# A projection stage that takes its input already transposed and applies the RMS norm's roots after the products

**Profiler page.** The page is one execution under the profiler, slowest core; times in us unless marked ns, Lnnn a source line. Parts: engine busy times, 40 slices in busy tenths (PEclk is TensorE's granted clock), DMA queues, the critical chain, the costliest instruction groups (busy, mean ns, idle before and its releaser), DMA issues. The chain is left out here.

```text
span 2761.4 us, 44514 instructions
## 1 busy us (share of the span) xinstructions
PE 2616.6 (95%) x16803; PEld 2207.9 (80%) x16803; DVE 1783.7 (65%) x3800; ACT 1045.1 (38%) x1927; POOL 689.9 (25%) x585
## 2 busy tenths in 40 slices
PE   7999999999899998679989999899999999999997
PEld 6888888878777776458868888799998888788886
DVE  6722567332688884657667766755655677887778
ACT  4312333010576774223355555555553111221113
POOL 1167212120244543201210000100002443333332
PEclk9999999999999998899999999999999999999999
DMA  5368543254355457966837878778859776887672
GB/s 186 141 209 275 193 150 124 100 208 143 115 168 182 146 166 273 404 255 243 313 128 232 277 270 274 248 264 309 292 196 357 271 252 238 279 295 238 220 260 88
DMA packets 339533, 620.08 MB, mean 225 GB/s; under 512 B 36224, under 2 KB 239172, under 8 KB 325623
## 3 DMA queue, kind: packets, MB, share of 16 engines
q1 hardware_dynamic: 272140, 522.51, 54.6%
q10 hardware_dynamic: 66042, 90.72, 9.0%
q0 software_dynamic: 1152, 4.19, 0.4%
HBM read 446.84 MB, written 237.61 MB: 248 GB/s over the span
## 5 line engine op out<-in xcount | busy, mean ns | idle before, releaser
L3633 DVE TENSOR_TENSOR mlp_acc<-mlp_acc,bank 128x512 f32<-128x512 f32 x440 | 298.7, 684 | 141.5 <-PE bank L2921 137.0
L2919 PE MATMUL bank<-mlp_wd,mlp_u_hi 128*128 128x512 f32 x896 | 350.3, 391 | 8.8 <-DVE mlp_acc L3633 5.0
L2920 PE MATMUL bank<-mlp_wd,mlp_u_hi 128*128 128x512 f32 x896 | 349.4, 390 | 0.0
L2921 PE MATMUL bank<-mlp_wd,mlp_u_lo 128*128 128x512 f32 x896 | 349.4, 390 | 0.0
L3402 ACT ACTIVATE mlp_u_hi<-mlp_u_raw 128x768 fp32r<-128x768 f32 x126 | 113.1, 945 | 445.3 <-POOL mlp_u_raw L3270 444.9
L2919 PE MATMUL bank<-mlp_h_hi,mlp_wu_hi 128*128 128x272 f32 x896 | 259.3, 289 | 9.3 <-DVE mlp_h_lo L3491 4.8
L2920 PE MATMUL bank<-mlp_h_lo,mlp_wu_hi 128*128 128x272 f32 x896 | 258.9, 289 | 0.0
L2921 PE MATMUL bank<-mlp_h_hi,mlp_wu_lo 128*128 128x272 f32 x896 | 257.9, 288 | 0.0
L294 PE MATMUL p_bank<-p_w_hi,p_hT_hi 128*128 128x512 f32 x640 | 250.4, 391 | 5.6 <-DVE p_stage L838 5.6
L296 PE MATMUL p_bank<-p_w_hi,p_hT_lo 128*128 128x512 f32 x640 | 249.1, 389 | 0.0
L295 PE MATMUL p_bank<-p_w_lo,p_hT_hi 128*128 128x512 f32 x640 | 249.0, 389 | 0.0
(11 more groups left out here) (455 smaller groups left out, 5943.0 us busy)
## 6 DMA issues: line engine op xcount, KB each, us to landing
mlp_wd<-wd SPq DMA_DIRECT2D x31, 2048.0 KB, 8.0
mlp_wd<-wd SPq DMA_DIRECT2D x32, 1536.0 KB, 7.6
mlp_u_raw<-u SPq DMA_DIRECT2D x256, 128.0 KB, 2.4
out_win_k_sample<-in_cache_k SPq DMA_DIRECT2D x48, 680.0 KB, 9.0
out_win_v_sample<-in_cache_v SPq DMA_DIRECT2D x48, 680.0 KB, 8.9
mlp_wu_raw<-in_w_up SPq DMA_DIRECT2D x31, 1024.0 KB, 6.3
p_w_raw<-in_w_tok SPq DMA_DIRECT2D x10, 2048.0 KB, 10.0
wd<-mlp_un_hi SPq DMA_DIRECT2D x21, 896.0 KB, 4.5
```

What stands on the lines that cost most here:

```text
L2919: nc.tensor.matmul(out, ah, bh, start=fresh and k == 0, stop=False, skip_group_check=not fresh)
L2920: nc.tensor.matmul(out, ah, bl, start=False, stop=False, skip_group_check=not fresh)
L2921: ins = nc.tensor.matmul(out, al, bh, start=False, stop=k == n - 1, skip_group_check=not fresh)
L3633: v.tensor_tensor(a, a, b[:], ALU.add).then_inc(summed, 1)
```

**Timings so far.**

| | us |
|---|---|
| median of 3 runs | 2760.98 |
| lowest, highest | 2754.66, 2761.34 |
| the profiled execution | 2763.24, span 2761.4 |
| TensorE (PE) busy in the span | 2616.6 (95%) |
| VectorE (DVE) busy | 1783.7 (65%) |
| ScalarE (ACT) busy | 1045.1 (38%) |
| GpSimd (POOL) busy | 689.9 (25%) |
| TensorE busy in the first 10 us | 0.63 |
| TensorE busy from 10 to 20 us | 6.16 |
| TensorE busy from 20 to 30 us | 7.93 |
| TensorE busy from 100 to 200 us | 100.00 |
| TensorE busy from 200 to 300 us | 97.93 |
| TensorE busy from 430 to 600 us | 166.43 |

**Computes.**

```python
def rms_norm(x, g):
    xf = x.astype(jnp.float32)
    y = xf * lax.rsqrt(jnp.mean(xf * xf, axis=-1, keepdims=True) + EPS)
    return (y * g.astype(jnp.float32)).astype(x.dtype)
...
def mixer_block(h, pos, past, w_in, b_gate, w_conv, b_conv, mh_norm_g, w_out):
    proj = jnp.einsum('btd,dc->btc', h, w_in)
    qa, ka, va, qk_raw, vb, ob, gates = jnp.split(proj, IN_SPLITS, axis=-1)
...
    xp = jnp.concatenate([conv_buf.astype(h.dtype), qk_raw], axis=1)
    conv = b_conv + sum(xp[:, w:w + T] * w_conv[w] for w in range(CONV_W))
    new_conv = xp[:, T:]
    qb, kb = jnp.split(jax.nn.silu(conv), 2, axis=-1)
...
        a_p, sp = mixer_block(rms_norm(hp, norm1_g[l]), pos_p, None, *params)
        a_s, ss = mixer_block(rms_norm(hs, norm1_g[l]), pos_s, past, *params)
        hp = hp + a_p
        hp = hp + sqrelu_mlp(rms_norm(hp, norm2_g[l]), w_up[l], w_down[l])
```

**Patch.** The host gives the input a second time, transposed (`x_t`), and the gain as one value for each partition. ScalarE and VectorE split the transposed, not normed input times the gain straight into `hT_hi` and `hT_lo` (class `Columns`), with no transposes on TensorE. The sums of squares still come from the input in rows, by ScalarE (class `Roots`, 17 tiles), and the roots are applied to the products: by VectorE as a factor for each partition in the token blocks and in the gates, and in the channel chunks by GpSimd (`scale`), which multiplies each copied piece of `raw` by `rbc`, a copy of the roots spread over all partitions through TensorE. `conv` waits for these multiplications instead of the copies.

```diff
-class Norm:
...
+class Columns:
...
+    def act_piece(self, act, p):
+        at = slice(p * self.PIECE, (p + 1) * self.PIECE)
         for k in range(KC):
...
+            if k % 2 == 0:
+                act.wait_ge(self.piece_in[p][k // 2], 16)
+            self.nc.scalar.activation(self.hi[:, k, at], self.pieces[p][:, k], ACT.Copy,
+                                      scale=self.gain[:, k:k + 1]).then_inc(self.hi_ready, 1)
+
+    def dve_piece(self, dve, p):
...
+            self.nc.vector.scalar_tensor_tensor(self.lo[:, k, at], self.pieces[p][:, k], self.gain[:, k:k + 1],
+                                                self.hi[:, k, at].bitcast(F32), ALU.mult, ALU.subtract).then_inc(self.lo_ready, 1)
...
+class Roots:
+
+    BATCHES = (slice(0, 4), slice(4, 8), slice(8, TILES))
...
+    def of(self, T):
+        return self.q[:, 7, T:T + 1]
...
+    def square(self, act, T):
+        act.wait_ge(self.row_in[T], 16)
+        self.nc.scalar.activation(self.homes[T], self.homes[T], ACT.Square, accum_out=self.q[:, 0, T:T + 1]).then_inc(self.ssq, 1)
...
             def head():
...
                 load_first()
+                sp.dma_start(gain[:], K.norm1_g).then_inc(gain_in, 16)
+                for q in range(4):
+                    cols.load_piece(sp, 0, q)
+                sp.dma_start(wg_raw[:], K.w_gate).then_inc(wg_in, 16)
+                for q in range(4):
+                    cols.load_piece(sp, 1, q)
+                sp.wait_ge(hi_ready, 1)
+                sp.dma_start(wq_raw, K.w_qk[1]).then_inc(wq_in, 16)
                 sp.dma_start(st24, K.state_conv).then_inc(state_in, 16)
...
+                for T in range(6):
+                    roots.load(sp, T)
...
+            def scale(g, c, j, q):
+                at, w = GC[g][q], min(GW[g][q], SPLIT - GC[g][q])
+                pool.wait_ge(qk_out, QB[g] + NPC[g] * c + q + 1)
+                made = raw[:, j, 3 + at:3 + at + w]
+                ins = nc.gpsimd.tensor_tensor(made, made, rbc[:, at:at + w], ALU.mult)
+                if q == 2:
+                    made = sraw[:, j, :, 3:3 + DEC_T]
+                    ins = nc.gpsimd.tensor_tensor(made, made, rbc[:, SPLIT:SPLIT + NS].rearrange("p (b t) -> p b t", b=DEC_B),
+                                                  ALU.mult)
+                ins.then_inc(qk_scaled, 1)
...
-                with pool.Fori(1, 4) as i:
...
+                with pool.Fori(2, 4) as i:
                     for j in range(2):
+                        for q in range(NPC[g]):
+                            scale(g, 2 * i + j - 2, j, q)
                         lo(base + 2 * i + j, wq_lo[j], wq_hi[j], qr)
...
+            def spread(n, q, w):
+                act.wait_ge(rb_mm, n + 1)
+                nc.scalar.activation(rbc[:, 512 * q:512 * q + w], bank[(4, 5, 7)[q]][:, 0:w], ACT.Copy).then_inc(rb_ready, 1)
...
-                    norm.act_head(act, lambda: round_first(0), head_gates)
...
+                    round_first(0)
+                    act.wait_ge(gain_in, 16)
+                    cols.act_piece(act, 0)
+                    head_gates()
+                    cols.act_piece(act, 1)
+                    head_state()
+                    for T in range(4):
+                        roots.square(act, T)
+                    act.wait_ge(roots.ssq, 4)
+                    evac(0, 0, 0, 0, False)
+                    roots.act_root(act, 0)
+                    round_chunk(0, 1, 1, (cols.lo_ready, KC))
+                    spread(0, 0, 512)
+                    for T in range(4, 8):
+                        roots.square(act, T)
+                    evac(0, 0, 0, 1)
+                    roots.act_root(act, 1)
+                    round_chunk(0, 2, 0, (qk_mm, n))
+                    for T in range(8, 13):
+                        roots.square(act, T)
+                    spread(1, 1, 512)
+                    store_gates(0)
+                    act.wait_ge(roots.ssq, 5)
+                    evac(0, 1, 1, 0, False)
+                    evac(0, 1, 1, 1)
+                    for T in range(13, TILES):
+                        roots.square(act, T)
+                    squash(0, 0, 0)
+                    store(0, 0, 0)
...
             def conv(g, c, j, stored, between=None):
...
-                dve.wait_ge(qk_out, QB[g] + NPC[g] * (c + 1))
+                dve.wait_ge(qk_scaled, QB[g] + NPC[g] * (c + 1))
...
-                chain.link(v.tensor_copy(stage[:, slot], bank[2 + s][:]))
...
+                chain.link(v.tensor_scalar(stage[:, slot], bank[2 + s][:], r, None, ALU.mult))
...
+                    dve.wait_ge(rb_ready, q + 1 if g == 0 else 5)
...
+                    chain.link(v.tensor_tensor(stage[0:8, q, 0:w], stage[0:8, q, 0:w], rbc[0:8, at:at + w], ALU.mult))
...
+                    if g == 0 and t:
+                        cols.dve_tile(dve, t - 1, P)
...
+            def spread(q, tiles):
+                for n, T in enumerate(tiles):
+                    last = nc.tensor.transpose(bank[(4, 5, 7)[q]][:, n * P:(n + 1) * P], roots.of(T).broadcast_to([P, P]), ident[:])
+                return last
...
-                    norm.pe_group(pe, n, between)
...
+                    pe.wait_ge(lo_ready, 1)
+                    first(0, 0, arrive(0))
+                    pe.wait_ge(wg_lo_ready, 1)
+                    gates(0, 0)
...
+                    first(0, 1, arrive(KC))
+                    pe.wait_ge(roots.ready, 1)
+                    pe.wait_ge(act_state, 1)
+                    spread(0, range(4)).then_inc(rb_mm, 1)
                     gates(0, 1)
...
+                    chunk(0, 1, 1, new=True)
...
-                    tokens(0, 4, 0, turn=True)
...
+                    tokens(0, 4, 0)
...
+        "x": x, "x_t": c(x.reshape(ROWS, KC, P).transpose(2, 1, 0)), "norm1_g": c(np.asarray(i["norm1_g"])[0].reshape(KC, P).T),
```

More of the change, by code:

```diff
@@ L86, in __exit__ @@
         return self.fori.__exit__(*e)
-class Norm:
[L91 to L153, removed]
-        for k in range(KC):
[L155 to L163, removed]
-        last.then_inc(self.hi_ready, 1)
[L166 to L173, removed]
-        last.then_inc(self.lo_ready, 1)
[L176 to L206, removed]
@@ new lines, with __init__, load_piece, load_tile @@
+class Columns:
+    PIECE, PIECES = 512, 2
+    HEAD = KC * PIECES
+    def __init__(self, nc, sem, x_t, pieces, tiles, gain, hi, lo):
+        self.nc, self.x_t, self.pieces, self.tiles, self.gain, self.hi, self.lo = nc, x_t, pieces, tiles, gain, hi, lo
+        self.piece_in = [[sem(f"p1_xp_in{p}{q}") for q in range(4)] for p in range(2)]
+        self.tile_in = [sem(f"p1_xt_in{s}") for s in range(2)]
+        self.hi_ready, self.lo_ready = sem("p1_x_hi"), sem("p1_x_lo")
+    def load_piece(self, sp, p, q):
+        k = slice(2 * q, 2 * q + 2)
+        sp.dma_start(self.pieces[p][:, k], self.x_t[:, k, p * self.PIECE:(p + 1) * self.PIECE]).then_inc(self.piece_in[p][q], 16)
+    def load_tile(self, sp, n):
+        if n >= 2:
+            sp.wait_ge(self.lo_ready, self.HEAD + n - 1)
+        T = 8 + n
+        sp.dma_start(self.tiles[:, n % 2], self.x_t[:, :, T * P:(T + 1) * P]).then_inc(self.tile_in[n % 2], 16)
+    def act_piece(self, act, p):
+        at = slice(p * self.PIECE, (p + 1) * self.PIECE)
+        for k in range(KC):
+            if k % 2 == 0:
[3 more added lines that the diff above has]
+    def dve_piece(self, dve, p):
+        at = slice(p * self.PIECE, (p + 1) * self.PIECE)
+        for k in range(KC):
+            dve.wait_ge(self.hi_ready, KC * p + k + 1)
+            self.nc.vector.scalar_tensor_tensor(self.lo[:, k, at], self.pieces[p][:, k], self.gain[:, k:k + 1],
+                                                self.hi[:, k, at].bitcast(F32), ALU.mult, ALU.subtract).then_inc(self.lo_ready, 1)
+    def act_tile(self, act, n, w):
+        act.wait_ge(self.tile_in[n % 2], 16 * (n // 2) + 16)
+        for k in range(KC):
+            last = self.nc.scalar.activation(self.hi[:, k, n * P:n * P + w], self.tiles[:, n % 2, k, 0:w], ACT.Copy,
+                                             scale=self.gain[:, k:k + 1])
+        last.then_inc(self.hi_ready, 1)
+    def dve_tile(self, dve, n, w, beside=False):
+        dve.wait_ge(self.hi_ready, self.HEAD + n + 1)
+        for k in range(KC):
+            hi = self.hi[:, k, n * P:n * P + w]
+            for dst in (self.lo[:, k, n * P:n * P + w], self.hi[:, k, n * P + w:n * P + 2 * w])[0:2 if beside else 1]:
+                last = self.nc.vector.scalar_tensor_tensor(dst, self.tiles[:, n % 2, k, 0:w], self.gain[:, k:k + 1],
+                                                           hi.bitcast(F32), ALU.mult, ALU.subtract)
+        last.then_inc(self.lo_ready, 1)
@@ new lines, with __init__, load, act_root @@
+class Roots:
+    BATCHES = (slice(0, 4), slice(4, 8), slice(8, TILES))
+    def __init__(self, nc, sem, rows_of, homes, stats):
+        self.nc, self.rows_of, self.homes, self.q = nc, rows_of, homes, stats
```

(223 more changed lines are left out.)

72 lines of the change are left out of this document (18 added, 54 removed).

**Estimate beforehand.** TensorE was taken to bound the projection, but only while the chunk loop beside it keeps up. Start -2, behind the first group's tokens -10, first group's chunks +15, second group's +16 gave +19 us: 2780 us, range 2756 to 2798 us.

**Outcome.** Change in run time: +1.2%.

The changed kernel takes 2792.36 us (median of 4 runs, 2786.76 to 2798.95) against 2760.04 us for the kernel before (median of 4 runs, one more than in the table of the profile before). The ratio is 1.0122, with a 95% interval from 1.0106 to 1.0137: 32 us slower, 12 us more than the 2780 us predicted and inside the range.

A forecast was written before the change was run, and what follows sets the result against it.

The forecast's parts named there:

- The size of it for one chunk: Channel chunks, both groups: GpSimd multiplications inside the loop make each chunk about 2.4 us longer.
- The path half: Channel chunks: the last piece's GpSimd multiplication adds 1.3 us to the path, about 1.2 us in the second group.
- The standstill half: Channel chunks: the first piece's GpSimd multiplication falls into a conv and VectorE stands still, adding 1.2 us.
- The step that failed: Behind the first group's tokens: missing transposes save about 9 us and the waits there 1 us, a term of -10.
- The start: Start of the kernel: TensorE reaches the second chunk some 15 us earlier, the first conv only about 2 us earlier.
- the 22.4 us of transposes: TensorE in the projection: all 136 transposes, 22.4 us busy, go, along with 16.5 us of waits before them.
- two steps too pessimistic: Channel chunks: six to seven longer chunks cost 15 us in the first group and 16 us in the second.
- the opposite case: Chunk loops: multiplications hide in slack without holding up VectorE; 19 and 10 us kept, about 2735 us; faster: chance 0.14.

**Why the prediction was right in direction and range, and which step missed.**

**The main cause: GpSimd's multiplications lie in a loop that was already full.** The q and k chunks run in a closed loop beside TensorE: conv on VectorE, sigmoid on ScalarE, multiplication on VectorE, last copy of the next chunk on ScalarE, next conv. In the kernel before one round took 10.97 us in the first group while TensorE needed 10.9 us for a chunk (48 products, one begun every 0.2275 us), and 12.2 us in the second; in neither did TensorE stand still. The prediction said that multiplications on GpSimd make this round longer and that TensorE then waits. It was right: with the multiplications left out of the changed kernel the time fell from 2792.4 to 2768.0 us, 24 of the 32 us lost, and the interval from 12.7 back to about 11.0 us.

**The size of it for one chunk was set too high.** 2.4 us were predicted, half for the multiplication of the last piece on the path (the chain of waits that sets the round) and half for a standstill of VectorE during that of the first. Against the kernel before, the mean over the seven intervals rose by 1.25 us in the first group (11.04 to 12.29) and 1.76 us in the second (12.19 to 13.95), 8.7 + 12.3 = 21 us in all, not 31. The path half was right: VectorE's wait before a conv grew from 1.38 to 2.56 us. The standstill half was too large: the conv stretch grew from 7.00 to 7.54 us, 0.5 us and not 1.2 us. The weights' lo operation on GpSimd, 2.4 us for each chunk, already stopped VectorE in the kernel before, during the three later steps (6.12 us against 3.93 us alone). Now it stopped the first step (2.73 us against 0.81 us), and the first piece's multiplication, right behind it, lengthened the three later steps to 4.75 us only. GpSimd bore a part of that collision: this multiplication took 1.54 us, the last piece's 1.09 us. That the two engines do stop each other was shown apart: the same multiplications into a buffer that nobody reads, with no one waiting, still cost 13 us (2781.4 against 2768.0 us).

**The step that failed: 10 us were to come back behind the first group's tokens.** The prediction took the 9 us of transposes and 1 us of waits there as won, since it looked at TensorE alone. The stretch got 10 us longer instead (from 8.3 us late at the first group's first token tile to 18.3 us late at the second group's first conv), an error of 20 us. With the transposes gone, the split of the next group's tile went to ScalarE (2.45 us) and VectorE (2.19 us) as eight small operations each, and VectorE did it ahead of writing out the finished token tile. ScalarE in turn began the next split only when that token tile had been written out. This made a new loop of 6.77 us for a tile without TensorE in it, against 6.34 us before, with TensorE needing 5.44 us. With the two steps on VectorE exchanged, and nothing else, a tile took 5.44 us and the kernel 2782.3 us, 10 us less. Behind the last tile comes a chain for the sample tile for which TensorE waits 7.9 us: ScalarE waits 5.7 us for a weight load and rounds it (1.1 us), then splits the tile in eight operations, and VectorE in sixteen. Even the exchange brought none of the 10 us back: with it the stretch was as long as in the kernel before (240.4 against 240.1 us). There TensorE's longest stop was 5.4 us for the sample tile, and some 28 products ran slow in this stretch. That these two took the 10 us is read from the trace and not shown by a run; another place for this split was not tried.

**The start brought almost nothing, as predicted.** The prediction let TensorE reach its second chunk 15 us earlier and still put only 2 us into the sum, since the first conv also waits for squares, roots, spread roots and gates. TensorE began its second chunk at 33.5 us against 48.9 us, and the first conv began at 49.34 us against 49.77 us. TensorE ran ahead and then stood still for 5.75 us, waiting for a copy that ScalarE makes only after thirteen squares and the store of the gates.

**What the prediction left out: the saved transposes came back as slow products.** It counted the 22.4 us of transposes as work that goes. But TensorE's busy time stayed at 2616.7 us, since after the new stops its products ran at about half the rate for 3 to 6 us each time: some 85 slow products up to the mixers against 7 before, about 15 us by an estimate from their starts.

**How the misses met.** The sum was -2 - 10 + 15 + 16 = +19 us. By the starts of the same instructions it is -0.4 + 10.0 + 8.7 + 12.3 = +30.6 us; 5 us more come before the mixers and 4 us go again after them, for which the sum had no term. One step too optimistic by 20 us, the start by 2 us, and two steps too pessimistic by 10 us together gave 2780 for a measured 2792 us. That the time fell into the range was in part luck: the errors partly cancelled. Of the opposite case, about 2735 us with the multiplications hidden in slack (2761 less 19 and 10 us is 2732 us), the runs show that even with no multiplications at all and the better tile order the kernel takes 2758 us: in none of these runs did the saving of transposes at the start and at the change of groups reach the path that sets the end.

**What to carry to other kernels.**

Before moving work from the bounding engine to idle ones, measure the period of every loop that runs beside it: where that period already equals the bounding engine's, a step added to the chain of waits is paid once per round, however idle its engine is (here 1.2 us for a multiplication of 1.1 us). A busy share of 25% for GpSimd said nothing here; a round of 10.97 us against 10.9 us of TensorE work said all. And where work changes engines, redo the order in which each engine takes its steps: a short split placed ahead of the write-out that frees a buffer cost 10 us, and exchanging the two gave them back.

**What the runs showed of the hardware.**

- VectorE and GpSimd stopped each other here, and not only in operations with two tensor inputs. A step of 0.81 us with one tensor input (`TENSOR_SCALAR`, 128x1024) took 2.73 us when it began 0.2 us after a GpSimd operation of 2.41 us, so it ended 0.6 us after that one. The Trainium skill, page "SBUF — State Buffer", section "Who interferes with whom", says that VectorE in one of its 2-port modes, which `tensor_scalar` can enter, contends with GpSimd: whoever issues first gets the shared port pair for the whole instruction, and the other is blocked. The trace agrees in the main: 84.03 + 2.41 = 86.44, and VectorE's step ended at 86.99 us. These last 0.55 us are less than the 0.81 us that the step takes alone, so a part of it must have run before or beside the GpSimd operation. GpSimd was held up too: a multiplication of 128x512 that began during this step took 1.54 us, one with VectorE idle 1.09 us.
- Standing still cost TensorE twice. After the idle 5.75 us the products of the changed kernel began every 0.43 us for 6 us, and then every 0.23 us; the windows show the granted clock (the third value from the end) at 0.50, the lower of the two levels, 1.2 GHz:

```profile
50.80:54.00 3.20, 3.16 (x8) 2.49 (x9) 3.13 (x3) 3.20 (x6) 3.14 (x2) 0.50 0.00 0
...
501.40:506.00 4.60, 4.59 (x11) 3.67 (x12) 1.54 (x5) 2.39 (x2) 3.94 (x1) 0.50 0.40 154
```

  About 14 products at 0.2 us more are some 3 us for each such stop, an estimate from these rows. Not every stop had this cost: after those of 1.3 to 1.5 us in the first group's chunks the products began every 0.23 us at once. And at the start, after the wait of 10.15 us, the products also began every 0.43 us for 6 us, although the granted clock of that stretch reads 1.00: there only the starts of the products show the lower rate. The second row follows a wait of 2.98 us at the start of the second group's tokens, where the delay against the kernel before still grew by some 5 us up to the mixers.
